# Four pairs of modulation products between a mixer's output and the experts, in place of two

### What does this kernel compute?

```python
m = silu(cond) @ w_ada[l] + b_ada[l]      # 6 * 1024 values: shift, scale, gate of both sub-layers
h = x * (1 + scale) + shift
x = layer_norm(ALPHA * x + (1 + gate) * f(h))
```

### What does the change do?

The mid stage has four pairs in place of two. Pairs 0 and 1 stay in the layer norm. The units of pair 2 stand behind the second and the fourth router product, in bank 3; of pair 3 the first unit stands behind the third token tile and the second inside the gather. VectorE adds pairs 1 and 2 at the end of its layer norm, where pair 1 was added in the route before, and pair 3 in the middle of the expert choice. The attention layers have six pairs in place of eight: the one in the prelude and the one behind the first score are gone, and the rest keep their places. In layer 0, heads 5 and 6 have one pair in place of two. The total stays 48.

```diff
+HEAD_PAIRS = (2, 2, 2, 2, 2, 1, 1, 2)
+ADA_PLAN = [(("start", 0), 4), (("head", 0), sum(HEAD_PAIRS))]
 for _l in range(DEPTH - 1):
     if _l:
-        ADA_PLAN.append((("mixer", _l), 8))
-    ADA_PLAN += [(("mid", _l), 2), (("tail", _l), 2)]
+        ADA_PLAN.append((("mixer", _l), 6))
+    ADA_PLAN += [(("mid", _l), 4), (("tail", _l), 2)]
...
-SWEEP_ADA = {4: (2, 0), 10: (3, 0), 16: (4, 0), 17: (5, 0), 18: (5, 1), 19: (6, 0), 20: (6, 1), 21: (7, 0), 22: (7, 1)}
+SWEEP_ADA = {4: (0, 0), 10: (1, 0), 16: (2, 0), 17: (3, 0), 18: (3, 1), 19: (4, 0), 20: (4, 1), 21: (5, 0), 22: (5, 1)}
...
-            def ada_unit(q, u, x, bank=7):
+            def ada_unit(q, u, x, bank=7, ahead=0):
                 landed(pe, u)
-                ahead = 1 if q < 4 else 0
+                ahead = 1 if q < 4 else ahead
                 if x == 0 and q > ahead:
                     pe.wait_ge(mod_ready, q - ahead)
...
                 score(0)
-                ada_pair("mixer", l, 1)
...
                 gqa_rotate(H, 0)
-                ada_pair("mixer", l, 0)
...
                 tile("in", 1, 1, 0)
-                ada_pair("mixer", l, 0)
...
             def moe(l):
+                def mid_unit(n, x, bank):
+                    ada_unit(ADA_AT["mid", l] + n, ada_place("mid", l, n, x), x, bank, 1)
                 for kt in range(KT):
...
+                    if ada and kt in (1, 3):
+                        mid_unit(2, kt // 2, 3)
...
                 token_tile(1)
+                if ada:
+                    pe.wait_ge(mod_ready, ADA_AT["mid", l] + 3)
                 token_tile(2)
+                if ada:
+                    mid_unit(3, 0, 7)
...
                 for m in range(4):
                     gather_piece(l, 0, m)
+                    if ada and m == 1:
+                        mid_unit(3, 1, 7)
...
                 if ada:
-                    pe.wait_ge(mod_ready, ADA_AT["mid", l] + 2)
+                    pe.wait_ge(mod_ready, ADA_AT["mid", l] + 4)
...
-                if stage and stage[0] == "tail":
+                if stage:
                     stage_add(*stage, 1)
+                    if stage[0] == "mid":
+                        stage_add(*stage, 2, 3)
...
-                if ada:
-                    stage_add("mid", l, 1)
                 low_part(0)
...
                 v.step(one_hot(as16(o1), as16(t2), NE, C("first16"), m3[:, 0:TT]))
+                if ada:
+                    stage_add("mid", l, 3)
```

More of the change, by code:

```diff
@@ L64 @@
 GQA_TILES = (H, H + 1, H + 2, H + 3) + tuple(range(H))
-GQA_LOADS = [("w", 0), ("w", 1), ("w", 2), ("ada", 0), ("ada", 1), ("w", 3), ("ada", 2), ("w", 4), ("ada", 3), ("w", 5),
-             ("ada", 4), ("ada", 5), ("ada", 6), ("ada", 7)]
+GQA_LOADS = [("w", 0), ("w", 1), ("w", 2), ("w", 3), ("ada", 0), ("w", 4), ("ada", 1), ("w", 5),
+             ("ada", 2), ("ada", 3), ("ada", 4), ("ada", 5)]
 MLA_UP_FREE = (-1, 0, 1, 3, 3, None, 4, 5)
-MLA_LOADS = [("in", 2), ("kr", 0), ("in", 0), ("in", 1), ("ada", 0), ("q", 0), ("kv", 0), ("ada", 1), ("q", 1), ("kv", 1),
-             ("ada", 2), ("q", 2), ("kv", 2), ("ada", 3), ("q", 3), ("kv", 3), ("ada", 4), ("ada", 5), ("ada", 6), ("ada", 7)]
+MLA_LOADS = [("in", 2), ("kr", 0), ("in", 0), ("in", 1), ("q", 0), ("kv", 0), ("q", 1), ("kv", 1),
+             ("ada", 0), ("q", 2), ("kv", 2), ("ada", 1), ("q", 3), ("kv", 3), ("ada", 2), ("ada", 3), ("ada", 4), ("ada", 5)]
 LOADS = {"gqa": GQA_LOADS, "mla": MLA_LOADS}
@@ L79 @@
 JOINTS = {4: 1, 10: 2, 16: 3}
-SWEEP_ADA = {4: (2, 0), 10: (3, 0), 16: (4, 0), 17: (5, 0), 18: (5, 1), 19: (6, 0), 20: (6, 1), 21: (7, 0), 22: (7, 1)}
-SWEEP_TURNS = {5: 2, 11: 3, 17: 4, 19: 5, 21: 6, 23: 7}
+SWEEP_ADA = {4: (0, 0), 10: (1, 0), 16: (2, 0), 17: (3, 0), 18: (3, 1), 19: (4, 0), 20: (4, 1), 21: (5, 0), 22: (5, 1)}
+SWEEP_TURNS = {5: 0, 11: 1, 17: 2, 19: 3, 21: 4, 23: 5}
 CTXS, LATS = slice(0, CTX), slice(CTX, T)
@@ L157 @@
 ADA_PAIRS = DEPTH * ADA_UNITS // 2
-ADA_PLAN = [(("start", 0), 4), (("head", 0), 2 * H)]
+HEAD_PAIRS = (2, 2, 2, 2, 2, 1, 1, 2)
+ADA_PLAN = [(("start", 0), 4), (("head", 0), sum(HEAD_PAIRS))]
 for _l in range(DEPTH - 1):
     if _l:
-        ADA_PLAN.append((("mixer", _l), 8))
-    ADA_PLAN += [(("mid", _l), 2), (("tail", _l), 2)]
+        ADA_PLAN.append((("mixer", _l), 6))
+    ADA_PLAN += [(("mid", _l), 4), (("tail", _l), 2)]
 ADA_AT = {}
@@ L177, in gdn_order @@
                 order.append(("w", h + 1, half))
-            if l == 0:
+            if l == 0 and half < HEAD_PAIRS[h]:
                 order += [("ada", h, 2 * half), ("ada", h, 2 * half + 1)]
@@ L206, in unit_plan @@
         if ada:
-            stage(("mid", l), 4)
+            stage(("mid", l), 8)
         stage(("moe", l), PARTS * NE)
@@ L619, in mix_unit, with head_pair @@
             return unit_at["mix", l] + load_offset(LOADS[KINDS[l]], what, j) + x
+        def head_pair(h, pair):
+            return ADA_AT["head", 0] + sum(HEAD_PAIRS[:h]) + pair
         def ada_place(stage, l, n, x):
@@ L694, in _ @@
                         else:
-                            load(I["w_ada"][2 * ADA_AT["head", l] + 4 * h + k], u0 + n)
+                            load(I["w_ada"][2 * head_pair(h, 0) + k], u0 + n)
                     for k in range(4):
@@ L851, in head_ada @@
             def head_ada(l, h, pair):
-                if l == 0:
+                if l == 0 and pair < HEAD_PAIRS[h]:
                     for x in range(2):
-                        ada_unit(ADA_AT["head", l] + 2 * h + pair, head_unit(l, "ada", h, 2 * pair + x), x)
+                        ada_unit(head_pair(h, pair), head_unit(l, "ada", h, 2 * pair + x), x)
             def gdn(l):
@@ L2233, in ada_add, with stage_add @@
                     wide(b_pairs[:, 4 * q:4 * q + 4], 2), ALU.add).then_inc(mod_ready, 1)
-            def stage_add(stage, l, n):
+            def stage_add(stage, l, n, bank=7):
                 q = ADA_AT[stage, l] + n
-                ada_add(q, ada_place(stage, l, n, 1), q)
+                ada_add(q, ada_place(stage, l, n, 1), q, bank)
             def head_add(l, h, pair):
-                q = ADA_AT["head", l] + 2 * h + pair
-                ada_add(q, head_unit(l, "ada", h, 2 * pair + 1), q)
+                if pair < HEAD_PAIRS[h]:
+                    q = head_pair(h, pair)
+                    ada_add(q, head_unit(l, "ada", h, 2 * pair + 1), q)
             def first_modulated():
@@ L2607, in sweep @@
                 weights(0)
-                stage_add("mixer", l, 1)
                 for n in range(H * TT):
@@ L2649, in gqa @@
                 rotate(q_kall[:, :, P + PAST:NK], q_qkv[:, H:H + 2, LATS], 5, P, "cos128", "sin128", 0).then_inc(rot_done, 1)
-                stage_add("mixer", l, 0)
                 gqa_pair_ready(0)
```

### What does the profiler show before the change?

The page is one execution under the profiler, slowest core; times in us unless marked ns, Lnnn a source line. Parts: engine busy times, 40 slices in busy tenths (PEclk is TensorE's granted clock), DMA queues, the critical chain, the costliest instruction groups (busy, mean ns, idle before and its releaser), DMA issues.

```text
span 2165.3 us, 45010 instructions
## 1 busy us (share of the span) xinstructions
PE 2015.4 (93%) x18880; PEld 1403.3 (65%) x18881; DVE 1336.2 (62%) x2625; ACT 1028.3 (47%) x1779; POOL 246.3 (11%) x363
## 2 busy tenths in 40 slices
PE   6999999899998999899899998998999999989996
PEld 4666666557776676587656665776566666647774
DVE  3666666437896342689832325898666666538896
ACT  3344334226774251576523314766444444326774
POOL 1422222110001000100010001000322232100000
PEclk8999999999999999999999999999999999999998
DMA  9244334345896444488734353888311121125880
GB/s 396 88 164 147 123 139 166 143 139 207 281 326 220 146 158 190 156 306 299 261 124 154 119 214 136 303 302 308 104 64 62 49 70 46 46 81 192 281 305 31
DMA packets 56911, 381.21 MB, mean 176 GB/s; under 512 B 6400, under 2 KB 10624, under 8 KB 12144
## 3 DMA queue, kind: packets, MB, share of 16 engines
q1 hardware_dynamic: 51696, 373.00, 48.2%
q10 hardware_dynamic: 4608, 4.20, 0.6%
q0 software_dynamic: 384, 0.89, 0.1%
HBM read 373.96 MB, written 4.10 MB: 175 GB/s over the span
## 4 chain that ended last, share of the span: by engine, by line
PE 75%; DVE 16%; ACT 4%; issue 3%; DMA 1%; SPq 0%; DVEq 0%; ACTq 0%
PE ps L846 15%; DVE e_wlo L2843 7%; PE ps L1513 5%; PE ps L1517 4%; PE ps L1516 4%; PE ps L796 4%; PE ps L772 4%; PE ps L752 3%; PE ps L987 3%; DVE bufx L2862 3%; PE ps L1300 3%; PE ps L1469 2%; PE ps L807 2%; ACT e_whi L1708 2%; PE ps L1401 2%
## 5 line engine op out<-in xcount | busy, mean ns | idle before, releaser
L2843 DVE TENSOR_TENSOR e_wlo<-ring,e_whi 128x1024 fp32r<-128x1024 f32 x384 | 455.1, 1220 | 71.7 <-ACT e_whi L1708 70.2
L1708 ACT ACTIVATE e_whi<-ring 128x1024 fp32r<-128x1024 f32 x384 | 402.5, 1060 | 114.6 <-PE ps L1517 111.5
L846 PE MATMUL ps<-bufh,ring 128*128 128x384 f32 x1024 | 390.6, 503 | 2.2 <-ACT scratch L1708 0.7
L1513 PE MATMUL ps<-e_whi,e_hs 128*128 128x512 f32 x512 | 211.0, 412 | 35.5 <-DVE e_wlo L2843 32.4
L846 PEld LDWEIGHTS ps<-bufh,ring 128*128 128x128 f32 x1024 | 176.3, 190 | 93.5 <-issue 17.5
L1708 ACT ACTIVATE scratch<-ps 128x384 f32<-128x384 f32 (+6 forms) x311 | 109.1, 368 | 212.9 <-PE ps L846 53.0
L1517 PE MATMUL ps<-e_whi,e_hs 128*128 128x512 f32 x512 | 200.7, 392 | 0.0
L1516 PE MATMUL ps<-e_wlo,e_hs 128*128 128x512 f32 x512 | 200.0, 391 | 0.0
L2980 POOL TENSOR_SCALAR bufx<-bufo,x_gb 128x384 f32<-128x384 f32 x56 | 37.6, 686 | 1061.9 <-DVE bufo L2279 1061.9
L1513 PEld LDWEIGHTS ps<-e_whi,e_hs 128*128 128x128 f32 x512 | 96.0, 188 | 77.4 <-ACT e_whi L1708 51.9
L2372 DVE SCALAR_TENSOR_TENSOR scratch<-scratch,par 128x386 f32<-128x386 f32 x192 | 128.4, 669 | 4.8
(11 more groups left out here) (311 smaller groups left out, 3488.8 us busy)
## 6 DMA issues: line engine op xcount, KB each, us to landing
ring<-in_moe SPq DMA_DIRECT2D x192, 1024.0 KB, 4.9
ring<-in_w_ada SPq DMA_DIRECT2D x96, 1024.0 KB, 6.3
ring<-in_gdn_w_in SPq DMA_DIRECT2D x32, 1024.0 KB, 7.0
ring<-in_gdn_w_out SPq DMA_DIRECT2D x8, 1024.0 KB, 5.0
ring<-in_gqa_w_in SPq DMA_DIRECT2D x6, 1024.0 KB, 5.0
ring<-in_gqa_w_out SPq DMA_DIRECT2D x4, 1024.0 KB, 7.3
ring<-in_mla_w_out SPq DMA_DIRECT2D x4, 1024.0 KB, 8.1
ring<-in_mla_w_in SPq DMA_DIRECT2D x3, 1024.0 KB, 5.0
```

Source lines behind the costliest of these rows:

```text
L846: last = mm(ps[:, head_bank(n, m), 0:T], w[:, m % 2, kt, :], bufh[:, kt, :], start=(kt == 0), stop=(kt == KT - 1))
L1513: first = mm(out, parts[0], whi, start=start, stop=False)
L1708: return op(out, in_, ACT.Copy, **kw)
L2843: return tt_(e_wlo[:, b, :], w, e_whi[:, b, :].bitcast(F32), ALU.subtract)
```

### How fast was the old version?

| | |
|---|---|
| median of 3 runs | 2169.0 us (2166.23 to 2172.78) |
| span of the profiled execution | 2165.3 us |
| TensorE matmul busy | 2015.4 us, 93% |
| VectorE busy | 1336.2 us, 62% |
| ScalarE busy | 1028.3 us, 47% |
| the chain that ended last, by engine | PE 75%, DVE 16%, ACT 4%, issue 3%, DMA 1% |
| modulation matmuls (L752) | 3072 of them, 106.7 us busy, 16.1 us of idle time before them |

### What was predicted before the run?

The prediction took TensorE, busy 93% of the span, to bound the kernel where the change acts. Its terms, -6.3 + 3.0 - 1.2 - 2.1 = -6.6 us, gave 2162.5 us, range 2156 to 2169.

### Did it help?

New time over old: 0.9969, so close to no change.

The changed kernel takes 2163.24 us (median of 20 runs, 2156.87 to 2171.13), the kernel before 2168.91 us in the same number of runs. The ratio is 0.9969, with a 95% interval of 0.9958 to 0.9980: 5.7 us, or 0.3%, faster by the medians.

The account below looks back on a forecast made before the run.

Parts of the forecast that it names:

- the heads: Layer 0 heads: two modulation pairs leave, each saving 1.7 us, most of a pair's time; 3.4 us in all.
- the routes: Three routing stages take the six pairs: +3.0 us for units, -1.2 for the add, -2.1 for the clock.
- the attention layers: Pairs leaving the preludes save 1.9 and 1.0 us, those after the first score about 0; 2.9 us in all.
- the pair in the GQA prelude: Grouped-query attention prelude: the pair is itself a link of the chain of waits, so removal saves 1.9 us.
- the one in the MLA prelude: Latent-attention prelude: removing the pair was counted as half a pair, saving 1.0 us.
- the two pairs behind the first score: Each attention layer: the pair runs while ScalarE and VectorE do the softmax, so removal saves about 0.
- one unit in each gather: Each routing stage: the last added unit lies in the TensorE-bound gather, costing 1.0 us, 3.0 in all.
- VectorE's add: Routing stages: the add for pair 1 leaves the routing chain, saving about 0.4 us each, 1.2 in all.
- a clock that a busier TensorE keeps up: Routing stages, first gather half: busier TensorE may keep the clock up, at most 1.4 us each; half counted, 2.1.
- The other side: Removed pairs were fillers returning some 2 us; routing stages lose 3 us each, giving 2176 us; slower by over 0.3%: chance 0.06.

### Why the prediction came out, and which steps of it did not

The prediction was 2162.5 us in a range of 2156 to 2169; the kernel took 2163.24 us. That the total was met so closely is luck: the heads gave 3.6 us and the routes 0.9 us more than forecast, the attention layers 5.3 us less.

**Main cause of the measured outcome.** The gain is made in layer 0: in the last heads, from which two modulation pairs (64 matmuls each, 1.9 us) were taken, and in the route, where two more pairs keep the clock up. With layer 0 changed alone the kernel took 2161.59 us (ratio 0.9961), with layers 1 and 2 changed alone 2172.19 us (ratio 1.0017, 1.0000 to 1.0035). The table has the stages as means over the traces of all kernels that were run. "Norm and route" runs from the mean product of the norm behind a mixer to the first expert product.

| stage | with the pairs as before, us | with the pairs as after, us | difference |
|---|---|---|---|
| heads 6 and 7 of layer 0, to the output projection | 57.0 (3 traces) | 50.1 (3) | -7.0 |
| output projection of layer 0, to the norm (same code) | 70.1 (3) | 68.3 (3) | -1.8 |
| norm and route, layer 0 | 35.0 (2) | 33.2 (5) | -1.8 |
| norm and route, layer 1 | 33.5 (34.6 and 32.4) | 33.2 (5) | -0.3 |
| norm and route, layer 2 | 32.4 (2) | 33.3 (5) | +0.9 |
| GQA, norm to output projection | 133.9 (3) | 133.3 (4) | -0.6 |
| MLA, norm to output projection | 176.6 (3) | 179.6 (4) | +3.0 |

The sum is -7.6 us. The medians differ by 5.7, and the interval of the ratio covers 4.3 to 9.1 us. (Stages with filler products are left out. Where a kernel has fillers elsewhere, its other stages count with the kernel whose pairs they have.) The table is no finer than that: the heads ahead of the first row, the same TensorE code in all, end between 340.0 and 346.3 us, and the trace of the kernel with layer 0 changed alone is of an execution of 2149.38 us, 12 us below that kernel's median.

**Heads of layer 0: mechanism right, size wrong.** The forecast took most of each pair's 1.9 us for two pairs, 3.4 us. Measured were 7.0 (5.7 between the two kernels' own traces). The pairs' own 3.8 us went in full. With them went about 4 us of idle time that TensorE had spent ahead of the small 32x32 products with no releaser shown, against a wait on VectorE that grew from 0.3 to 2.2 us. The rest, near 1 us, is the clock: its mean over the stretch was 0.97, 0.97 and 0.99 with the pairs, 0.97, 1.00 and 1.00 without. With the products put back alone the stretch took 54.3 us, with the loads put back alone 52.6, with both 57.0 and with neither 50.1: both seem to take part, each by one trace. The whole kernel took 2165.58 us (ratio 1.0002) with the products back and 2169.85 us (1.0011) with the loads back, so by that measure the loads weigh more than the stretch shows. What causes the idle time is open. The Trainium skill, "Runtime: NRT & Kernel Launch", section "Instruction fetch mechanics", says that an engine's instructions are streamed in by a DMA queue in 16 KiB blocks of 256, at a cost "mostly hidden". The profile lists such a queue (158 packets, 2.59 MB), and a cause of that kind would fit a stall that grows with instructions and with loads; no run shows that it is the cause, and if it is, some 4 us were not hidden here.

**Attention layers: the step that failed.** The forecast counted a gain of 1.9 us for the pair in the GQA prelude, 1.0 for the one in the MLA prelude, and 0 for the two pairs behind the first score: 2.9 in all. Measured were -0.6 us in the GQA layer and +3.0 in the MLA layer, a loss of 2.4. It treated a pair as either on the path (worth its time) or a filler, work that stands in a wait (worth nothing). Taking out a filler was worth less than nothing, because the clock fell behind the wait that it left.

In the MLA layer TensorE then waited 1.05 and 1.46 us, the granted clock behind those waits was 0.76 and 0.62 in the changed kernel in place of 1.00, and the next 24 and 8 products took 10.55 and 4.44 us in place of 7.99 and 2.75. Three of the four traces without the pairs have 180.2 us for the stage, the fourth 177.9; with them it is 176.3 twice and 177.3. At the second place the eight products took 4.44 us in all four traces without the pair and 2.75 in all with work there. At the first the link is looser: the 24 products took 9.68 to 10.58 us without the pair, but also 9.36 in one trace with it, and 9.57 (clock 0.83) with unread products in its place.

In the GQA layer the pair in the prelude was on the path as forecast: 1.5 us were gained in two traces (132.4 us) and nothing in the other two (134.3), where the clock fell behind the prelude and its six projection products took 3.54 and 3.20 us in place of 2.10. Behind the first score the missing pair left a wait of 2.50 us, and the clock did not fall behind it in any of the four traces.

With unread products put back at the four places the kernel took 2159.35 us and the MLA stage 177.3: more work, no more time. The Trainium skill, "TensorE: Matmul & The Clock Gate", section "The HAM clock gate (the 'warmup' mystery)", says that the array's clock is gated by how busy TensorE has been recently, between the two levels seen here. These traces agree in the main, the second MLA place above all; but how long TensorE stood did not by itself tell where the clock fell, as the wait of 2.50 us shows.

**Routes: mechanism right, sizes off.** The forecast was +3.0 for one unit in each gather, -1.2 for VectorE's add, which leaves the route, and -2.1 for a clock that a busier TensorE keeps up, about -0.3 us over three layers; measured were -1.2. The unit in the gather cost 1.01 us as forecast. The other three units found idle time: with unread products at all four places and nothing else changed, norm and route of layer 2 went from 32.4 to 33.4 us, the one unit's time. With the change itself it is 33.2 to 33.4 us, so the add is worth some 0.2 us a layer and not 0.4. The clock gave more than the forecast had, which read only the first gather half: with two pairs norm and route takes 32.4 us where the clock holds and 34.6 to 35.1 where it falls, with four always 33.2 to 33.4, in 15 cases. So four pairs cost 0.8 us and save 2.2 to 2.7 where the clock would have fallen: in both traces with two pairs in layer 0, in one of two in layer 1, in none of two in layer 2.

**The other side** was forecast at 2176 us, with the attention pairs as mere fillers and 3 us lost in each route. The first half was nearly true: three of the four attention pairs were fillers, and the fourth gave 1.5 us only where the clock held. The second was not: no route lost more than 1.0 us.

### What carries over to other kernels?

Ahead of moving work out of a stretch, look at what TensorE will do in its place. If it will wait, price what stands behind the wait at the lower clock too: here two removed fillers of 1.9 us made their stage 3 us longer. That is a risk to be priced with a chance, and no certainty: waits of 1.46 us were followed by the lower clock in four traces of four, waits of 2.50 us in none of four. Put movable work where the traces show the clock to fall, and compare a stage over several traces, as falls of the clock come and go from run to run.

### What did the runs show of the hardware that was not expected?

- Unread work can be free: 384 added matmuls in the routes gave a ratio of 0.9994 (0.9977 to 1.0012), and 256 in the attention layers 0.9956 (0.9938 to 0.9974) against 0.9969 (0.9958 to 0.9980) without them, all to the same kernel before.
- Removing 128 matmuls and their four 1 MB loads from the heads took 7.0 us from the stretch, nearly twice the matmuls' busy time, since idle time of 4.1 us with no releaser shown went down to 0.3.
- The four loads with only four products behind them may not be free either: in the one trace of that kernel the same stretch took 52.6 us, where three traces without the loads have 49.4 to 51.2, at a mean DMA share of 0.44.
- Stretches of unchanged code differ by several microseconds between traces: the output projection stage of layer 3 took 62.2 to 68.4 us in eight traces.
